# The opening of an eight-core mixer-layer kernel restaged for 512 tokens, later x tiles held back, weight loads reordered, and merge waits narrowed

## The edit

The first stage by hand now turns 512 tokens (turns 0 to 7); turns 8 to 15, with the squares, roots and scalings of x tiles 4 to 7, go to the scheduler. x tiles 4 to 16 are issued by SyncE, and only once part 3 of ada_w has landed. On GpSimd's queue the first head's weights come before branch A's. In unit 0 of the projections and of branch A the 512-token halves come in another order, with a counter order of their own. In the merge, the wait for all stores from zst stands at units 6 and 7, one buffer each, instead of both at unit 0. Some copies in DRAM and the first clearing of a work buffer are issued at other points.

```diff
-    def __init__(self, nc, st, name, steps):
+    def __init__(self, nc, st, name, steps, first=None):
         self.sem = st.enter_context(nc.semaphore(name))
         self.steps = steps.split()
+        self.first = (first or steps).split()
         self.n = 0
 
     def at(self, unit, step):
-        return unit * len(self.steps) + self.steps.index(step) + 1
+        return unit * len(self.steps) + (self.steps if unit else self.first).index(step) + 1
 
...
-    def f_tokens(nb):
-        return [("F", n, "ev") for n in range(16 + 8 * nb, 24 + 8 * nb)]
+    def f_tokens(b):
+        return [("F", n, "ev") for n in range(8 * b, 8 * b + 8)] if b else [("F", 0, "in")]
 
     def projs():
         for u in range(2 * NH):
-            for j in JS:
-                for nb in range(2):
-                    first = f_tokens(nb) if u == 1 else [("F", 0, "lh1")] if u == 2 else [("F", nb, "in")] if u == 0 else []
+            for j, nb in [(j, nb) for j in JS for nb in range(2)] if u else [(j, nb) for nb in range(2) for j in JS]:
+                for _ in range(1):
+                    first = f_tokens(2 * u + nb) if u < 2 else [("F", 0, "lh1")] if u == 2 else []
                     if u == 0:
                         first.append(("F", 0, "wh"))
                     yield st("pe", ("proj", u, "pa", j, nb), 0.9, *first, reader=("proj", u, "ev", j, nb))
...
-                for j, ev, eng in ((0, "h", "act"), (1, "c", "dve"), (3, "z", "act"), (2, "b", "dve")):
-                    for nb in range(2):
+                parts = ((0, "h", "act"), (1, "c", "dve"), (3, "z", "act"), (2, "b", "dve"))
+                for part, nb in [(x, nb) for x in parts for nb in range(2)] if v else [(x, nb) for nb in range(2) for x in parts[:3]] + [(parts[3], nb) for nb in range(2)]:
+                    for j, ev, eng in (part,):
                         load = []
                         if f and b == 0 and nb == 0:
                             yield st("dma", k(f"w{j}"), 9.0, ("A", v - 1, *{0: ("t0", 0), 1: ("t0", 0), 3: ("m", 0), 2: ("m", 1)}[j]))
                             load = [k(f"w{j}")]
-                        yield st("pe", k(f"pa{j}", nb), 0.9, *load, *(f_tokens(nb) if v == 1 else [("F", nb, "in"), ("F", j, "wA")] if v == 0 else []), reader=k(ev, nb))
+                        yield st("pe", k(f"pa{j}", nb), 0.9, *load, *(f_tokens(2 * v + nb) if v < 2 else []), *([("F", j, "wA")] if v == 0 else []), reader=k(ev, nb))
...
-                    if j == 1:
+                    if nb and j == (1 if v else 3):
...
-        for nb in range(2):
-            yield st("dma", ("F", nb, "in"), 0.5 + 3.2 * nb)
-        for j, us in ((0, 0.5), (1, 2.0), (3, 3.5), (2, 5.0)):
+        yield st("dma", ("F", 0, "in"), 0.5)
+        for j, us in ((0, 1.5), (1, 3.0), (3, 5.0), (2, 7.0)):
             yield st("dma", ("F", j, "wA"), us)
-        yield st("dma", ("F", 0, "wh"), 9.0)
-        for i in range(8, 17):
-            yield st("dma", ("F", i, "x"), 1.0 + 1.6 * (i - 8))
-            yield st("act", ("F", i, "fs"), 1.05, ("F", i, "x"))
-            if i in (11, 16):
-                yield st("act", ("F", i // 16, "rt"), 0.5, ("F", i, "fs"), table="exp")
+        yield st("dma", ("F", 0, "wh"), 0.5)
+        for i in range(4, 17):
+            yield st("dma", ("F", i, "x"), 5.0 + 1.5 * (i - 4) if i < 8 else 11.0 + 1.8 * (i - 8))
+            yield st("act", ("F", i, "fs"), 1.25, ("F", i, "x"))
+            if i in (7, 11, 16):
+                yield st("act", ("F", i // 4 - 1 if i < 16 else 2, "rt"), 0.5, ("F", i, "fs"), table="exp")
...
-        for n in range(16, 33):
+        for n in range(8, 33):
             b = n // 8
             after = [("F", i, "xh") for i in (range(4 * b, 4 * b + 4) if n < 32 else (16,))]
-            if n >= 19:
+            if n >= 11:
                 after.append(("F", n - 3, "ev"))
             yield st("pe", ("F", n, "turn"), 0.86, *after)
...
-            yield st("pool", k("init"), 1.45, *([] if G < 2 else last), *old)
+            yield st("pool", k("init"), 1.45, *([("F", 15, "turn")] if G < 2 else last), *old)
...
-        p_c = count("p_c", " ".join(f"p{j}{nb}" for j in JS for nb in range(2)))
-        a_e = count("a_e", " ".join(f"e{j}{nb}" for j in JS for nb in range(2)))
+        p_c = count("p_c", " ".join(f"p{j}{nb}" for j in JS for nb in range(2)), " ".join(f"p{j}{nb}" for nb in range(2) for j in JS))
+        a_e = count("a_e", " ".join(f"e{j}{nb}" for j in JS for nb in range(2)), " ".join(f"e{j}{nb}" for nb in range(2) for j in JS))
...
-            for i in (0, 2, 4, 6, *range(8, NT)):
+            for i in (0, 2, *range(4, NT)):
+                if i == 4:
+                    sp.wait_ge(s_ada[3], 16)
                 if i == 16:
                     sp.wait_ge(p_ct, 1)
                 sp.dma_start(out=fx[i] if i < 16 else fx[i][0:NS, :], in_=xp[i * 128:(i + 1) * 128, :] if i < 16 else xsm).then_inc(s_x[i], 16)
...
+            g.dma_start(out=wts[0][:], in_=wt3(w_head[0])).then_inc(s_w[0], 16)
             for j in (0, 1, 3, 2):
                 g.dma_start(out=wA[:, j], in_=wt3(w_bra[0, j])).then_inc(s_wA[j], 16)
-            g.dma_start(out=wts[0][:], in_=wt3(w_head[0])).then_inc(s_w[0], 16)
             g.dma_start(out=wab, in_=wt3(w_ab)).then_inc(s_wg, 16)
             g.dma_start(out=maskb[:], in_=maskb_d).then_inc(s_mk, 16)
             g.dma_start(out=sel24[:], in_=sel24_d).then_inc(s_mk, 16)
             g.dma_start(out=mkb[:].rearrange("p t l n -> p (t l n)"), in_=mks_d).then_inc(s_mk, 16)
-            for i in (3, 7):
-                scale_x(g, i, i // 2)
+            scale_x(g, 3, 1)
...
-            for i in (1, 3, 5, 7):
+            for i in (1, 3):
                 act.dma_start(out=fx[i], in_=xp[i * 128:(i + 1) * 128, :]).then_inc(s_x[i], 16)
             act.wait_ge(s_c, 32)
             tables.need("silu")
             act.activation(out=c17[0:17, :], in_=c17[0:17, :], func=AF.Silu).then_inc(a_silu, 1)
-            for p in range(4):
+            for p in range(2):
                 square(act, 2 * p)
                 square(act, 2 * p + 1)
                 root(act, tables, p, 2 * p, 2 * p + 2)
             act.wait_ge(d_mod.sem, d_mod.at(0, "ap"))
-            for n in range(0, 16, 2):
+            for n in range(0, 8, 2):
                 evict_act(act, n)
...
-            for n in range(16):
+            for i in range(4):
+                xh_ready(pe, i)
+            for n in range(8):
                 if n == ROT:
                     modulate(3)
-                if n % 8 == 0:
-                    for i in range(n // 2, n // 2 + 4):
-                        xh_ready(pe, i)
                 if n >= ROT:
-                    evicted(pe, n - ROT if n < 8 else (4, 2, 3)[n - 8] if n < 11 else n - 3)
+                    evicted(pe, n - ROT)
                 turn(pe, n)
...
-            for i in (4, 5):
-                scale_x(dve, i, 2)
...
-            scale_x(dve, 6, 3)
-            for n in range(5, 16, 2):
+            for n in (5, 7):
                 evict_dve(dve, n)
...
-                            if i == 0:
+                            if i == 1:
                                 sp.dma_start(out=tail_q_s_d[:, :, 0:2, :], in_=cbufq_d4[:, :, 1:3, :]).then_inc(s_tq, 16)
...
                     if u == 0:
-                        for i2 in range(2):
-                            g_.wait_ge(s_za[i2], 16 * 16)
                         g_.wait_ge(g_a.sem, g_a.at(15, "m1"))
+                    if 6 <= u < 8:
+                        g_.wait_ge(s_za[u - 6], 16 * 16)
                     if nb < 4:
...
-                            if j == JS[0] and 1 <= u < 8:
+                            if j == JS[0] and 1 <= u < 9:
                                 copy_part(u - 1)
...
-                            if h < NH - 1:
-                                copy_part(7 + h)
+                            if h < NH - 2:
+                                copy_part(8 + h)
```

More of the change, by code:

```diff
@@ L370, in f_squares @@
     def f_squares():
-        for nb in range(2):
-            yield st("dma", ("F", nb, "in"), 0.5 + 3.2 * nb)
-        for j, us in ((0, 0.5), (1, 2.0), (3, 3.5), (2, 5.0)):
+        yield st("dma", ("F", 0, "in"), 0.5)
+        for j, us in ((0, 1.5), (1, 3.0), (3, 5.0), (2, 7.0)):
             yield st("dma", ("F", j, "wA"), us)
-        yield st("dma", ("F", 0, "wh"), 9.0)
-        for i in range(8, 17):
-            yield st("dma", ("F", i, "x"), 1.0 + 1.6 * (i - 8))
-            yield st("act", ("F", i, "fs"), 1.05, ("F", i, "x"))
-            if i in (11, 16):
-                yield st("act", ("F", i // 16, "rt"), 0.5, ("F", i, "fs"), table="exp")
+        yield st("dma", ("F", 0, "wh"), 0.5)
[4 more added lines that the diff above has]
+                yield st("act", ("F", i // 4 - 1 if i < 16 else 2, "rt"), 0.5, ("F", i, "fs"), table="exp")
     def f_scales():
-        for i in range(8, 17):
```

(35 more changed lines are left out.)

## What the kernel has to compute

```python
def mixer_layer(x, c, buf_a, buf_b, s0, ada_w, ada_b, norm_pre, w_in, ...):
    mod = silu(c) @ ada_w + ada_b                       # 1024 x 3072 weights
    shift, scale, gate = split(mod, 3)
    h = rmsnorm(x, norm_pre) * (1 + scale) + shift      # needs mod and x
    proj = h @ w_in                                     # 1024 x 10256
    hA, cA, bA, zA, qkv, zB, beta, alpha, gA, gB = split(proj, offs)
    a_conv = causal_dwconv(cA * hA, buf_a, conv_a_w)
    yA = ((bA * a_conv) * silu(zA)) @ w_out_a           # branch A
    q, k, v = split(silu(causal_dwconv(qkv, buf_b, conv_b_w)))
    o, S = gated_delta_chunked(l2norm(q), l2norm(k), v, sigmoid(beta), g, s0)
    yB = (rmsnorm(o, onorm_w) * silu(zB)) @ w_out_b     # branch B, 8 heads
    merged = sigmoid(gA) * yA + sigmoid(gB) * yB
    return x + gate * rmsnorm(merged @ w_o, norm_post)
```

## Where the time went without the edit

| | before |
|---|---|
| device time, median of 3 runs (range) | 1145.89 us (1145.16 to 1146.23) |
| profiled execution: its own time | 1145.53 us |
| its span, slowest core (all cores) | 1144.0 us (1135.8 to 1144.0) |
| PE busy | 1037.6 us, 91% |
| PE's share of the chain that ended last | 71% (DMA 7%, issue 7%, DVE 5%, ACT 5%) |
| PE busy in 0 to 50 us / 50 to 90 us / 90 to 120 us | 10.21 / 32.70 / 28.68 us |
| granted TensorE clock, mean of the core | 0.973 |

### Its profile

How to read it: one execution, slowest core, us unless ns; L and a number is a source line. 1 busy time by engine, 2 the same in 40 slices (tenths; PEclk the granted TensorE clock), 3 DMA queues, 4 the chain that set the end, 5 groups by cost and what they waited for, 6 DMA issues and landing times.

```text
span 1144.0 us, 28943 instructions; the slowest of 8 cores (1135.8 to 1144.0 us)
## 1 busy us (share of the span) xinstructions
PE 1037.6 (91%) x8864; PEld 560.9 (49%) x8864; DVE 757.1 (66%) x1379; ACT 732.6 (64%) x1567; POOL 473.9 (41%) x744
## 2 busy tenths in 40 slices
PE   0579999999999999899999999899889899999996
PEld 0445455555556556455554555455444454444442
DVE  0354778888998888797898899887633233233235
ACT  2573768788788879688778878868543344334333
POOL 2123245555544656537457474738342311111110
PEclk9889999999999999899999999989889999999998
DMA  9966444205330243246309243435924541321124
GB/s 194 231 164 95 77 63 76 57 11 91 53 61 23 43 106 80 39 102 101 102 7 150 62 73 80 71 87 145 235 96 148 149 138 57 111 74 61 50 74 148
DMA packets 58972, 108.30 MB, mean 95 GB/s; under 512 B 12908, under 2 KB 39148, under 8 KB 54920
## 3 DMA queue, kind: packets, MB, share of 16 engines
q0 software_dynamic: 9312, 42.26, 22.4%
q1 hardware_dynamic: 48792, 62.01, 17.6%
q10 hardware_dynamic: 720, 2.18, 0.8%
HBM read 114.17 MB, written 37.08 MB: 132 GB/s over the span
## 4 chain that ended last, share of the span: by engine, by line
PE 71%; DMA 7%; issue 7%; DVE 5%; ACT 5%; SPq 3%; POOL 1%; DVEq 0%; ACTq 0%; POOLq 0%
PE ps_B L1636 15%; PE ps_B L1571 15%; PE ps_B L1791 15%; PE ps_B L1547 4%; PE ps_B L1808 3%; DMA sb_gws<-xsm 3%; SPq L966 3%; PE ps_B L1689 2%; PE ps_B L1699 2%; PE ps_B L1696 1%; ACT L63 1%; DMA S_s<-sb_arena 1%; DMA za_scratch<-sb_arena 1%; PE ps_B L1715 1%; DVE sb_arena L2226 1%
## 5 line engine op out<-in xcount | busy, mean ns | idle before, releaser
L1571 PE MATMUL ps_B<-sb_hT,sb_wt 128*128 128x512 bf16 x1024 | 262.9, 379 | 2.9 <-DVE sb_arena L2183 1.3
L1636 PE MATMUL ps_B<-sb_hT,sb_arena 128*128 128x512 bf16 x1024 | 264.7, 384 | 0.8 <-ACT sb_arena L1875 0.6
L2152 DVE SCALAR_TENSOR_TENSOR sb_arena<-sb_arena,sb_vecs 128x1024 f32<-128x1024 f32 x144 | 200.2, 1392 | 14.8 <-POOL sb_arena L1304 13.4
L63 ACT ACT_TABLE_LOAD x120 | 154.0, 1283 | 20.7 <-DVE sb_hvb L2268 7.8
L1636 PEld LDWEIGHTS ps_B<-sb_hT,sb_arena 128*128 128x128 bf16 x1024 | 90.0, 98 | 83.6 <-issue 7.8
L1571 PEld LDWEIGHTS ps_B<-sb_hT,sb_wt 128*128 128x128 bf16 x1024 | 88.4, 98 | 78.6 <-issue 6.5
L2012 ACT ACTIVATE sb_arena<-ps_B 128x256 bf16<-128x256 f32 x224 | 87.6, 396 | 60.6 <-PE ps_B L1689 59.1
L1226 POOL TENSOR_TENSOR sb_hT<-sb_arena 128x512 bf16<-128x512 f32 x24 | 30.4, 1267 | 173.0 <-DVE sb_arena L2258 173.0
L2222 DVE CAST_PREDICATED sb_arena<-sb_mkb,ps_B 128x256 bf16<-128x256 uint16 x160 | 68.6, 431 | 39.0 <-PE ps_B L1699 38.0
L1791 PE MATMUL ps_B<-sb_hT,sb_arena 128*128 128x512 bf16 x384 | 91.6, 382 | 0.8 <-issue 0.8
L2237 DVE SCALAR_TENSOR_TENSOR sb_arena<-sb_arena,sb_egl,ps_B 128x128 bf16<-128x128 f32 x240 | 74.5, 340 | 23.9 <-PE ps_B L1722 23.1
(11 more groups left out here) (294 smaller groups left out, 2183.1 us busy)
## 6 DMA issues: line engine op xcount, KB each, us to landing
sb_arena<-xp SPq DMA_DIRECT2D x26, 512.0 KB, 6.6
sb_arena<-w_bra POOLq DMA_DIRECT2D x32, 256.0 KB, 5.5
sb_wt<-w_head POOLq DMA_DIRECT2D x8, 1024.0 KB, 12.0
S_s<-sb_arena SPq DMA_DIRECT2D x8, 1024.0 KB, 5.8
y_p<-sb_arena SPq DMA_DIRECT2D x16, 512.0 KB, 2.9
sb_arena<-ada_w POOLq DMA_DIRECT2D x5, 1024.0 KB, 25.7
za_scratch<-sb_arena SPq DMA_DIRECT2D x32, 128.0 KB, 3.7
gate_weights_bf<-w_gate POOLq DMA_DIRECT2D x8, 512.0 KB, 8.6
```

Source lines behind the costliest of these rows:

```text
L63: self.act.preload_act_table_set(self.SETS[name])
L1571: ins = pe.matmul(out=bank(kind, u, "pa", j, nb)[:, :], lhsT=wt[:, k, j * 128:(j + 1) * 128], rhs=hT[:, k, t0:t0 + 512], start=(k == 0), s ...
L1636: ins = pe.matmul(out=bank(kind, v, f"pa{j}", nb)[:, :], lhsT=wA[:, j, k, :], rhs=hT[:, k, t0:t0 + 512], start=(k == 0), stop=(k == 7))
L2152: d_c[j].up(dve.scalar_tensor_tensor(out=acc, in0=pres[j][:, t:t + HW], scalar=vecs[:, V_CB + t * 24 + ch:V_CB + t * 24 + ch + 1], in1=acc ...
```

## Forecast, written ahead of the run

The prediction took TensorE (PE) to bound the kernel, busy 91% of the span. Opening 9 us (4 + 2 + 5 less 2) and merge 5 us: 1146 less 14 is 1132 us, between 1123 and 1142.

## On the chip

The kernel now needs 2.3% more time.

| | before | changed |
|---|---|---|
| device time, median of 4 runs each | 1145.53 us | 1172.07 us |
| ratio of the runs, 95% interval | | 1.0227 (1.0207 to 1.0247) |
| profiled span, slowest core (all cores) | 1144.0 us (1135.8 to 1144.0) | 1167.4 us (1158.7 to 1167.4) |
| TensorE busy; idle (span less busy) | 1037.6; 106.4 us | 1044.3; 123.1 us |

The change made the kernel slower by 2.27%, some 26 us. Of the 23.4 us between the two profiled spans, 16.7 us are more idle time of TensorE and 6.7 us are longer busy time for the same 8864 matmuls. The durations of these matmuls add up to 1377.1 us in both kernels, so they are not slower in sum; they overlap less. Busy time is therefore not a measure of work here. Highest values far above the medians (1293.71 us here) are executions in which some cores ran at a lower clock; ratios and intervals leave them out.

What follows compares the result with a forecast made beforehand.

Steps and rivals of the forecast that it cites:

- its hole of 6.4 us: Opening: TensorE lost 6.4 us where x's tiles were late; 5 us of it were to be gained.
- The last modulation weights: Opening: they gate every eviction, were to land at 34 us, projections starting near 45 us; 4 us for the earlier start.
- The price of 6.1 us: Opening: software queue's engine time per MB, counted for four weight loads alongside four x tiles at 1.6 us each.
- Turns 6 and 7: Opening: these two turns were to be done in dead time, a gain of 2 us.
- New gaps: Opening: late head weights and an order planned with optimistic landings were to cost 2 us.
- The merge: Unit 0's add: moving its wait for a store to units 6 and 7 was to remove TensorE idle, 5 us.
- Both stretches: Opening and merge: both were said to lie on the path, as TensorE is dense between them; 14 us together.
- The prediction's other side: Delta rule's preparation later or TensorE behind late landings, the rearranged middle costing more than both gains: 1152 us; slower 0.06.

## Review

### Why the prediction was wrong

The main cause of the loss is one step of ScalarE. It computes an exponential of per-head constants in 0.22 us, and has no dependency in the scheduler's model, in which the load of its input does not exist. With the opening restaged, the scheduler put it first in ScalarE's order, and its 12 KB load was issued behind all x tiles, landing at 73.5 us. ScalarE sat idle for 28.6 us, TensorE for 16.9 us behind it. The measured outcome was 2.27% slower, about 26 us, where a gain of 14 us had been forecast. With that load issued behind x tiles 0 and 2 and nothing else altered, the ratio to the kernel before fell from 1.0227 to 1.0059, which is 19 us of the 26 us; with the load ahead of all x tiles it was 1.0076. The same step put first in ScalarE's order in the kernel before cost 11 us by itself. The Trainium skill, "PSUM — Partial Sum Buffer", section "Engine vs sequencer instructions", says that ScalarE's queue is strictly first in, first out; the traces agree, as the evictions and squares behind the step all started only after it, at 73.7 us and later.

Point by point:

- TensorE was to have both halves of unit 0 to do while the later blocks of x arrive, so that its hole of 6.4 us shrinks (5 us of gain): this is the step that failed. It looked at TensorE and DMA alone. Work that TensorE could do was there, but its three banks are emptied by ScalarE and VectorE, in an order of their own that the change rebuilt. TensorE did 24 matmuls and then waited 16.9 us. The diff changed the modelled times and the dependencies of the steps that share ScalarE with this one, and the prediction asked of none of them where it would now stand.
- The last modulation weights were to land at 34 us instead of 44.8, and the projections to start near 45 us (4 us): the direction was right, the size not. The weights landed at 40.4 us, and the first projections started at 50.2 us. The price of 6.1 us of all DMA engines' time per MB on the software queue held: up to 40.4 us it took 29.0 us for 4.77 MB. But that is more than the four parts of 1 MB, so weights queued behind them were already under way, and the hardware queues took 9.6 us for 2.31 MB, where 6.4 us had been counted. For the projections the forecast counted on the head's weights; the new order had branch A's first, whose loads stood behind them.
- Turns 6 and 7 were to be done in dead time (2 us): they were, at 43.1 us, but it gained nothing, as TensorE waited 6.1 us for weights right behind them.
- New gaps were to cost 2 us: the gap for weights alone was 6.1 us. A slower stretch came on top: from 60 to 80 us the granted clock was 0.58 and 0.57 after the long idle stretch, and the next 16 matmuls of 128x512 took 5.58 us, where they took 3.62 us in the kernel with the load ahead of x. That is the lower of the two levels, 1.2 GHz, for most of the stretch, and costs 2 us. The Trainium skill, "TensorE: Matmul & The Clock Gate", section "What's actually happening", has the throttled state as the default that activity releases; the trace agrees, with the clock back at 1.00 from 80 us.
- The merge was to give 5 us: right. Alone in the kernel before, the moved waits took the time from 1147.64 to 1142.28 us, ratio 0.9945 (0.9923 to 0.9967), and TensorE's wait of 5.3 us was gone. In the full change it is hidden under the opening's loss.
- Both stretches were to lie on the path: right, and it is why most of the opening's loss reaches the end. The first step of the serial scan over the 128 chunks started at 177.8 us before and at 207.9 us after, 30 us late; the last started at 891.2 and 916.9 us, 26 us late, with the merge's gain in between. The kernels then ended 253 and 251 us later.

The prediction's other side had TensorE strung behind late landings, or the scan's preparation late, at 1152 us. That was of the right kind, and it had no word of the step on ScalarE; its price and its chance (0.06 for slower) were too small.

With the constants in time, the restaged opening still loses about 13 us to the kernel with the merge alone changed (1.0059 against 0.9945). The traces show that this loss too is complete before the serial scan begins. What TensorE did ahead of the scan's first step, slowest core of each profiled execution:

| | first step starts at | TensorE busy until then | idle until then |
|---|---|---|---|
| kernel before | 177.8 us | 127.3 us | 50.5 us |
| kernel before, merge's waits moved | 179.9 us | 126.8 us | 53.1 us |
| changed kernel | 207.9 us | 133.0 us | 74.9 us |
| changed, constants' load behind x tiles 0 and 2 | 192.1 us | 133.8 us | 58.3 us |

Moving the load took away 16.6 us of idle time and nothing of the busy time. Against the kernel with the merge alone changed 12.2 us are left at the scan's first step, 6.9 us of them longer busy time and 5.3 us idle; from there to the last step they take 707.5 and 708.9 us. Part of the busy time is work that the new order puts ahead of the scan (1099 matmuls instead of 1078).

Taking out the hold of x tiles moved the time from 1155.57 to 1152.85 us, and putting branch A's weights first again moved it from there to 1155.55 us, so neither holds this loss. What is left is the 512-token stage with its order, and the copies in DRAM and the first clearing of a work buffer at their new places, which no run took apart. With the constants' load behind x tiles 0 and 2, TensorE starts branch A's first parts with the clock low (granted 0.50 from 50 to 55 us; in the kernel before, turns ran in those 5 us, and branch A began at 56.5 us at 1.00), after a hole of 5.3 us for weights. Later it waits 4.3 us for a ScalarE eviction (ScalarE had itself waited 5.1 us for the gate's store to DRAM; 4.6 us in the changed kernel) and 2.1 us for a late step of the decay. In the kernel before, TensorE has neither wait. None of these was taken out by itself, so how the 13 us divide among them stays open.

### What to carry to other kernels

When a change rebuilds the order in which engines work, look on every engine for the first steps that wait for a DMA, and for steps that the scheduler believes to be free: a step without modelled dependencies floats to the front as soon as its neighbours move, and an in-order engine then waits for it with all that stands behind. The remedy measured here was to issue the small load early: 19 us of 26 came back. Giving the scheduler the load as a dependency of the step should do as well, but no run shows it. A smaller first stage starts the work earlier only if each engine, and each load, has the next piece ready when it is through.

### What the runs showed of the hardware

A load of 12 KB took from 17 to 36 us from issue to landing while the DMA engines were full. Issued behind all x tiles it took 29.5 us in the kernel before and 17.1 us in the changed one; behind x tiles 0 and 2 alone 35.6 us; ahead of all x tiles still 18.9 us (slowest core of each).

Issued ahead of the tiles it came with later turns. They began at 38.4 to 44.1 us over the eight cores, against 35.3 to 37.9 us with the load behind x tiles 0 and 2 and 33.4 to 37.0 us with it behind all of them. The ranges do not overlap, so the delay is real, but no trace here shows why 12 KB should cause it.

Matmuls whose durations have the same sum can fill more busy time. The changed kernel's add up to 1377.1 us like those of the kernel before, and their union is 6.7 us longer.
